# Conv stage of a hybrid decoder step: float32 projection replaced by a three-term f32r one, sixteen of the 31 taps moved to TensorE

## The chip, the core and the metric

The kernel runs on one core of a Trainium2 chip. The metric is the time of one execution on the device, in microseconds (us). PE is TensorE, DVE is VectorE, ACT is ScalarE, POOL is GpSimd and SP is SyncE. PSUM is the memory that PE writes; SBUF is the memory that all engines read.

## What is computed

One step of a two-layer decoder trunk on 512 prompt positions and 8 x 4 sample positions (544 columns), width 1024. Layer 0 is attention and experts, layer 1 a convolution module and experts. Only the convolution module is touched:

```
a = h @ w_pw1 + b_pw1                               # 1024 -> 2048
u = a[..., :1024] * sigmoid(a[..., 1024:])
ext = concatenate([hist, u], axis=1)                # 30 earlier positions
c = depthwise_conv(ext, w_dw, width 31) + b_dw      # one filter of 31 taps a channel
c = silu(layer_norm(c, ln_g, ln_b))
y = c @ w_pw2 + b_pw2
```

## The kernel before, in words

Channels lie on the 128 partitions, positions along the free axis. So the stage works in 8 channel blocks of 128 channels (k = 0 to 7). `conv_stage` writes one program for each engine, in one `nc.Block()`; each engine works through its own list in order, and semaphores tie the lists together. What each engine does for block k:

- PE: `value(k)` and `gate(k)` are the two halves of the projection, each 8 (input blocks) x 2 (column halves of 272) float32 matmuls, 16 in all. The trace holds two records for each float32 matmul, one a pass. Behind them come the taps of block k-1: 3 float32 matmuls of 512 columns against a diagonal matrix (L1244). At the end of the stage block 7 gets ten more of these (L1251), and the channel sums for the layer norm follow (L1279).
- ACT: `sigmoid(k)` (L1293), and 8 taps as products in SBUF (L1304).
- DVE: `glu(k)` (L1344, L1346, L1351) makes u, then 20 taps, one `tensor_scalar` (L1358) and `scalar_tensor_tensor` (L1366), each adding u times a tap to an accumulator in PSUM. Then two additions put the parts together (L1378, L1381).
- POOL: `samples(k)` convolves the 32 sample positions (L1399, L1405, L1406, L1407), and `add(k)` sums the products of ACT in SBUF (L1416).
- SP: the weights of the next `value` and `gate` into `wring`, 512 KB each.

`value(k+1)` overwrites the PSUM banks that `glu(k)` reads, and so waits for `u_done`. `semaphores_back()` clears the semaphores and makes all engines meet. The accumulator of a DVE tap is in PSUM, its other operand `shifted(k, j)` in SBUF:

```
acc2 = lambda b: ps[:, 6 + b, :]
o = v.scalar_tensor_tensor(a, shifted(k, j), col(k, V_DW + j), a, ALU.mult, ALU.add)
```

A later stage, `project_back_stage` (w_pw2), already computes its projection in three f32r terms with the class `Columns`: the weights are split into a rounded `high` (ACT, L1026) and the rest `low` (DVE, L1030), the operand into `x_high` (ACT, L1033) and `x_low` (DVE and POOL, L1037), and PE makes high x high, high x low and low x high, 48 matmuls of one pass for a column block (L1059).

Of the kernel before, what the change touches and what calls it, by code (L numbers as in the profile page):

```python
# [15 lines left out]
ACT = mybir.ActivationFunctionType  # L16
AX_X = mybir.AxisListType.X
ds = bass.ds
# [33 lines left out]
PE_TAPS = 3  # L52
ACT_TAPS = 8
END_TAPS = 10
assert ACT_TAPS % 4 == 0

# [38 lines left out]
def hybrid_step(nc, x_prompt, x_sample, cache_k, cache_v, state_conv, w_qkv, w_o, attn_sinks,  # L95
# [21 lines left out]
    with ctx:  # L117
# [1062 lines left out]
        def conv_stage():  # L1180
# [4 lines left out]
            diag = areaS[:, 3584:3584 + 2 * PE_TAPS * P].rearrange("p (b w c) -> p b w c", b=2, w=PE_TAPS)  # L1185
            end_diag = areaC[:, 3072:3072 + END_TAPS * P].rearrange("p (w c) -> p w c", w=END_TAPS)
            end_diag_ready = sem("end_diag_ready")
# [3 lines left out]
            landed = columns_landed["pw1"]  # L1191
            val_done, gate_done = sem("pw1_value_done"), sem("pw1_gate_done")
            sig_done, u_done, diag_ready = sem("sigmoid_done"), sem("u_done"), sem("diag_ready")
            taps_done, conv_done = sem("pe_taps_done"), sem("conv_done")
            product_ready, product_added = sem("product_ready"), sem("product_added")
            hist_copied, u_part = sem("hist_copied"), sem("u_part")
            tap_step, seg_step = sem("tap_step"), sem("seg_step")
# [4 lines left out]
            VEC_STEPS = CW - VEC_FIRST + 1  # L1202
            acc = lambda b: ps[:, 4 + b, :]
            acc2 = lambda b: ps[:, 6 + b, :]
            col = lambda k, n: chan[:, ds(k, 1), n:n + 1].rearrange("p k n -> p (k n)")
            shifted = lambda k, j: u_T[:, ds(k, 1), j:j + NP].rearrange("p k n -> p (k n)")

            with nc.Block() as block:
                @block.sync
                def _(sp):  # L1210
                    sp.dma_start(conv_sample[0, :, 0:HIST - NQ], state_conv[0, :, NQ:HIST]).then_inc(stored, 16)
                    with sp.Fori(1, KT) as k:
                        sp.wait_ge(val_done, k)
                        sp.dma_start(wring[:, 0], columns(w, k * P)).then_inc(landed[0], 16)
                        sp.wait_ge(gate_done, k)
                        sp.dma_start(wring[:, 1], columns(w, k * P + D)).then_inc(landed[1], 16)
                    sp.wait_ge(stored, 16)

                @block.tensor
                def _(pe):  # L1220
# [5 lines left out]
                    mm.then_inc(state_turned, 1)  # L1226

                    def value(k, ready=None):
                        pe.wait_ge(landed[0], 16 * k + 16)
                        after(pe, u_done, 2 * k)  # L1230
                        matmul_block(pe, 0, h_T, ready).then_inc(val_done, 1)

                    def gate(k):
                        pe.wait_ge(landed[1], 16 * k + 16)
                        after(pe, sig_done, k)
                        matmul_block(pe, 1, h_T).then_inc(gate_done, 1)

                    def taps(k, b, early, final=False):
                        pe.wait_ge(diag_ready, k + 1)
                        pe.wait_ge(u_done, 2 * k + 2)  # L1240
                        if not early:
                            pe.wait_ge(conv_done, k - 1)
                        for j in range(PE_TAPS):
                            mm = pe.matmul(acc(b), diag[:, b, j, :],  # L1244
                                           u_T[:, ds(k, 1), j:j + NP].rearrange("p k n -> p (k n)"),
                                           start=(j == 0), stop=(j == PE_TAPS - 1 and not final))
                        if final:
                            pe.wait_ge(end_diag_ready, END_TAPS)
                            for j in range(END_TAPS):
                                at = CW - END_TAPS + j  # L1250
                                mm = pe.matmul(acc(b), end_diag[:, j, :], u_T[:, k, at:at + NP],  # L1251
                                               start=False, stop=(j == END_TAPS - 1))
                        mm.then_inc(taps_done, 1)

                    value(0, scaled)
                    gate(0)
                    for k in (1, 2):
                        value(k)
                        gate(k)
                        if k == 1:  # L1260
                            pe.wait_ge(hist_ready, 1)
                        taps(k - 1, (k - 1) % 2, True)
                    with pe.Fori(1, 3) as i:
                        for j in (1, 2):
                            k = 2 * i + j
                            value(k)
                            gate(k)
                            taps(k - 1, (j - 1) % 2, False)
                    value(7)
                    gate(7)  # L1270
                    taps(6, 0, False)
                    taps(7, 1, False, True)

# [1057 lines left out]
```

## Time and profile before

| what | value |
|---|---|
| median of 3 runs | 1121.34 us (1120.1 to 1122.06) |
| the profiled execution | 1121.12 us, its span 1119.4 us |
| PE, DVE, ACT, POOL busy | 949.4, 428.6, 317.7, 324.8 us |
| conv stage in the span | 547.4 to 718.4 us |
| layer norm stage | 718.6 to 731.0 us |

The page cuts the span in 40 slices of 28 us. The stage lies in slices 20 to 26; there PE is busy nine tenths and more in most slices, DVE and POOL between five and eight. Elsewhere (experts above all) the program is not changed.

### The profile page before, as it was taken

What the parts mean: (1) busy time and instruction counts of PE and PEld (TensorE: products, weight loads), DVE (VectorE), ACT (ScalarE), POOL (GpSimd) and SP (SyncE); (2) the same over time, 40 slices, a digit from 0 to 9 for tenths busy, and PEclk for the clock granted to TensorE, in tenths of its full rate; (3) what the DMA queues carried; (4) which work ended last, traced back from release to release, by engine and by line L of the source; (5) the groups of instructions that cost most, each with busy time, mean ns of one, the idle gap of its engine ahead of it and who ended that gap; (6) DMA issues with size and microseconds to landing.
All of it is one profiled execution on the core that took longest, in us unless ns stands there. A gap on an engine that the chain in (4) does not pass through costs nothing. (4 is left out here: it accounts for less than half of the span.)

```text
span 1119.4 us, 18104 instructions
## 1 busy us (share of the span) xinstructions
PE 949.4 (85%) x6500; PEld 677.4 (61%) x6500; DVE 428.6 (38%) x993; ACT 317.7 (28%) x664; POOL 324.8 (29%) x467
## 2 busy tenths in 40 slices
PE   6999988968998877884799999769859987878867
PEld 5978878845555544542577776459745554544535
DVE  5167763263111111113409899862551111111115
ACT  6266652132111111112324434262311111111103
POOL 0800000014333222221058888220033333222120
PEclk8999999978999898996799999889969999889898
DMA  8421112696999999956222210125859999999924
GB/s 235 155 51 39 39 39 58 249 405 213 418 416 416 418 416 419 419 220 212 65 67 64 58 56 19 42 63 191 366 204 392 415 416 419 417 419 418 391 85 191
DMA packets 105507, 268.65 MB, mean 240 GB/s; under 512 B 33355, under 2 KB 71579, under 8 KB 80810
## 3 DMA queue, kind: packets, MB, share of 16 engines
q1 hardware_dynamic: 92950, 249.29, 57.8%
q0 software_dynamic: 11424, 17.87, 4.4%
q8 instruction: 44, 0.72, 0.3%
q10 hardware_dynamic: 1060, 0.53, 0.2%
q14 instruction: 29, 0.24, 0.1%
HBM read 266.13 MB, written 27.45 MB: 262 GB/s over the span
## 5 line engine op out<-in xcount | busy, mean ns | idle before, releaser
L1787 PE MATMUL ps<-ring,areaB 128*64 128x256 f32 x672 | 174.8, 419 | 36.4 <-DMA ring<-in_w_up 17.0
L1821 DVE COPY areaB<-ps 128x512 f32<-128x512 f32 x66 | 45.6, 691 | 378.5 <-PE ps L1804 378.5
L1788 PE MATMUL ps<-ring,areaB 128*64 128x256 f32 x672 | 175.1, 420 | 0.0
L1787 PEld LDWEIGHTS ps<-ring,areaB 128*64 128x64 f32 x672 | 98.0, 151 | 91.9 <-issue 33.5
L1833 POOL DMA_INDIRECT pair_rows<-areaB,idx x66 | 67.8, 1027 | 277.4 <-DVE areaB L1821 266.5
L1007 PE MATMUL ps<-h_T,wring 128*128 128x272 f32 x512 | 120.6, 397 | 4.7 <-DVE h_T L997 2.7
L1007 PEld LDWEIGHTS ps<-h_T,wring 128*128 128x128 f32 x512 | 97.6, 192 | 29.4 <-issue 6.6
L1812 ACT ACTIVATE v_rows<-ps 128x256 f32<-128x256 f32 x66 | 25.3, 383 | 295.3 <-PE ps L1788 295.3
L1788 PEld LDWEIGHTS ps<-ring,areaB 128*64 128x64 f32 x672 | 98.1, 151 | 0.0
L1366 DVE SCALAR_TENSOR_TENSOR ps<-areaB,chan,ps 128x512 f32<-128x512 f32 x142 | 95.0, 748 | 0.3
L1828 POOL DMA_INDIRECT areaC<-h_rows,idx x66 | 68.6, 1039 | 56.2 <-issue 45.7
L1809 ACT ACTIVATE areaB<-ps 128x512 f32<-128x512 f32 x66 | 39.4, 597 | 149.3 <-PE ps L1779 149.3
L1804 PE MATMUL ps<-ring,areaB 128*64 128x512 f32 x336 | 79.8, 593 | 1.4 <-DVE areaB L1818 1.4
L1416 POOL TENSOR_TENSOR areaC<-areaC 128x512 f32<-128x512 f32 x56 | 71.2, 1271 | 6.9
L1779 PEld LDWEIGHTS ps<-ident,areaC 128*128 128x128 f32 x264 | 28.8, 145 | 63.9 <-issue 48.7
L453 PE MATMUL ps<-mix_x_high,w_halves_A 128*128 128x272 f32 x320 | 60.1, 299 | 6.5 <-DVE w_halves_A L816 6.5
L1587 POOL IOTA areaS<- 128x10 f32 x2 | 0.3, 158 | 223.7 <-POOLq L115 172.4
L1787 PE MATMUL ps<-h_T,areaB 128*64 128x256 f32 x192 | 48.7, 412 | 13.0 <-issue 11.8
L1787 PE MATMUL ps<-areaA,areaB 128*64 128x256 f32 x192 | 48.9, 413 | 11.3 <-issue 8.9
L1779 PE MATMUL ps<-ident,areaC 128*128 128x128 f32 x264 | 45.1, 295 | 14.1 <-DMA areaC<-h_rows,idx 14.1
L1059 PE MATMUL ps<-x_high,w_halves_C 128*128 128x272 f32 x256 | 47.0, 298 | 10.8 <-POOL x_low L1037 9.8
L631 PE MATMUL ps<-o_high,w_halves_A 128*128 128x272 f32 x256 | 53.0, 300 | 3.7 <-DVE o_low L949 2.2
(342 smaller groups left out, 1749.4 us busy)
## 6 DMA issues: line engine op xcount, KB each, us to landing
ring<-in_w_gate SPq DMA_DIRECT2D x40, 1024.0 KB, 22.8
ring<-in_w_up SPq DMA_DIRECT2D x40, 1024.0 KB, 28.2
ring<-in_w_down SPq DMA_DIRECT2D x40, 1024.0 KB, 27.4
areaA<-in_w_gate SPq DMA_DIRECT2D x12, 1024.0 KB, 23.1
areaA<-in_w_up SPq DMA_DIRECT2D x12, 1024.0 KB, 28.9
wring<-in_w_down SPq DMA_DIRECT2D x12, 1024.0 KB, 28.4
h_T<-in_w_gate SPq DMA_DIRECT2D x12, 1024.0 KB, 23.7
h_T<-in_w_up SPq DMA_DIRECT2D x12, 1024.0 KB, 29.5
```

Of the source, the lines that this page charges most:

```text
L453: mm = pe.matmul(ps[:, bank + c, 0:TH], w[:, s, which, k, :], x[:, k, c * TH:(c + 1) * TH], start=(k == 0 and which == 0 and x is x_high), ...
L631: mm = pe.matmul(ps[:, 2 + n % 2 + 2 * c, 0:TH], w[:, s, which, k, :], o[:, k, c * TH:(c + 1) * TH], start=(k == 0 and which == 0 and o is ...
L1007: mm = pe.matmul(ps[:, 2 * s + c, 0:TH], wring[:, s, k, :], operand[:, k, c * TH:(c + 1) * TH], start=(k == 0), stop=(k == KT - 1))
L1059: mm = pe.matmul(ps[:, 2 * s + c, 0:TH], self.w[:, s, w, k, :], self.x[x][:, k, c * TH:(c + 1) * TH], start=(k == 0 and w == 0 and x == 0) ...
L1366: o = v.scalar_tensor_tensor(a, shifted(k, j), col(k, V_DW + j), a, ALU.mult, ALU.add)
L1416: gp.tensor_tensor(product_sum[:, b], products[:, 0, :] if m == 1 else product_sum[:, b], products[:, m % 4, :], ALU.add).then_inc(product ...
L1779: mm = pe.transpose(ps[:, odd, j * P:(j + 1) * P], rows_in[:, s, j * P:(j + 1) * P], ident[:, :])
L1787: pe.matmul(ps[0:CAP, 2 + odd, 0:F], rows, ring_gate(ws)[:, k, :], start=(k == 0), stop=(k == KT - 1))
L1788: mm = pe.matmul(ps[CAP:P, 2 + odd, 0:F], rows, ring_up(ws)[:, k, :], start=(k == 0), stop=(k == KT - 1))
L1804: mm = pe.matmul(ps[c * CAP:(c + 1) * CAP, 5 + odd, :], hid_T[:, s, k, :], ring_down(ws)[:, k, c * HALF:(c + 1) * HALF], start=(k == 0), s ...
L1828: return gp.indirect_dma_start(rows_in[:, s, :], None, h_half_rows, bass.IndirectOffsetOnAxis(idx[:, s:s + 1], 0), bounds_check=2 * T - 1, ...
L1833: return gp.indirect_dma_start(pair_half_rows, bass.IndirectOffsetOnAxis(idx[:, RING + s:RING + 1 + s], 0), rows_out[:, s, :], None, bound ...
```

## The change

It does the following, all in `conv_stage` but for the last three points.

- The projection uses `Columns`: 48 f32r matmuls in place of 16 float32 ones for each `value` and `gate`; for each of them ACT makes `high` and DVE `low` of the weights; before block 0 ACT makes `x_high` of all of h_T, and DVE and POOL four blocks of `x_low` each.
- Sixteen taps go to PE. `load_quads` copies u, by DMA from SBUF to SBUF, so that 4 time shifts of 32 channels lie on the 128 partitions; a matmul with 128 rows and 32 output columns then does 4 taps for 32 channels. 4 (`QUADS`) x 4 (channel groups) float32 matmuls of 512 columns make the block. The 16 copies of a block are issued by SP (8) and ACT (8).
- The weights of these matmuls are made by POOL, `weigh(k)`, a 128x512 `tensor_tensor`, from tap columns that 128 small matmuls at the start of the stage turn into place (L1245 in the new file).
- ACT keeps 6 taps, DVE 9 (two `tensor_scalar`, seven `scalar_tensor_tensor`); POOL adds five products in place of seven. DVE's accumulators `acc_vec` are in SBUF now, two of them, and `finish(k)` puts the parts together one block later in three additions.
- The channel sums of block k-3 run behind the taps of block k-1, inside the loop.
- The loops over k are written out, the banks of the sums change, and `semaphores_back()` stands once more, between the layer norm and w_pw2.

```diff
-            products = areaC[:, 0:2048].rearrange("p (b n) -> p b n", b=4)
-            product_sum = areaC[:, 2048:3072].rearrange("p (b n) -> p b n", b=2)
-            VEC_FIRST = PE_TAPS + ACT_TAPS
+            products = scratch[:, 8320:8320 + 2048].rearrange("p (b n) -> p b n", b=4)
+            product_sum = scratch[:, 10368:11392].rearrange("p (b n) -> p b n", b=2)
+            acc_vec = scratch[:, 11392:13440].rearrange("p (b i n) -> p b i n", b=2, i=2)
+            VEC_FIRST = 4 * QUADS + ACT_TAPS
...
+                def load_quads(eng, k, shifts):
+                    eng.wait_ge(u_done, 2 * k + 2)
+                    after(eng, taps_done, k - 1)
+                    for i in shifts:
+                        for g in range(4):
+                            eng.dma_start(u_quads[32 * i:32 * i + 32, k % 2, g, :],
+                                          u_T[32 * g:32 * g + 32, k, i:i + UQ]).then_inc(quads_landed[k % 2], 16)
...
+                    def taps(k):
+                        pe.wait_ge(tap_weights_ready, k + 1)
+                        pe.wait_ge(quads_landed[k % 2], 16 * 16 * (k // 2 + 1))
+                        after(pe, conv_done, k - 1)
+                        for w4 in range(QUADS):
+                            for g in range(4):
+                                mm = pe.matmul(acc(k % 2)[32 * g:32 * g + 32, :], tap_weights[:, k % 2, g, w4, :],
+                                               u_quads[:, k % 2, g, 4 * w4:4 * w4 + NP], start=(w4 == 0), stop=(w4 == QUADS - 1))
+                        mm.then_inc(taps_done, 1)
...
+                    value(0)
+                    pe.wait_ge(tap_cols_kept, 1)
+                    pe.wait_ge(hist_ready, 1)
+                    gate(0)
+                    for k in range(1, KT):
+                        value(k)
+                        gate(k)
+                        taps(k - 1)
+                        if k >= 3:
+                            sums(k - 3)
+                    taps(KT - 1)
+                    for k in range(KT - 3, KT):
+                        sums(k)
...
+                    for k in range(KT):
+                        if k + 1 < KT:
+                            cols.high(act, 0, k + 1)
+                        sigmoid(k)
+                        if k + 1 < KT:
+                            cols.high(act, 1, k + 1)
+                        load_quads(act, k, (2, 3))
+                        multiply(k)
...
+                    def taps(k):
+                        v.wait_ge(u_done, 2 * k + 2)
+                        steps = Steps(v, tap_step, VEC_OPS * k)
+                        after(v, conv_done, k - 1)
+                        for j in range(VEC_FIRST, CW):
+                            a = acc_vec[:, k % 2, (j - VEC_FIRST) % 2, :]
+                            if j < VEC_FIRST + 2:
+                                steps.done(v.tensor_scalar(a, shifted(k, j), col(k, V_DW + j), None, ALU.mult))
                             else:
+                                steps.wait_before_last()
+                                steps.done(v.scalar_tensor_tensor(a, shifted(k, j), col(k, V_DW + j), a, ALU.mult, ALU.add))
...
+                    for k in range(KT):
+                        if k + 1 < KT:
+                            cols.low(v, 0, k + 1)
+                        glu(k)
+                        if k + 1 < KT:
+                            cols.low(v, 1, k + 1)
+                        taps(k)
+                        if k >= 1:
+                            finish(k - 1)
+                    finish(KT - 1)
...
+                    weigh(0)
+                    for k in range(KT):
+                        if k + 1 < KT:
+                            weigh(k + 1)
                         samples(k)
+                        add(k)
```

DVE's list inside the loop, before, at the end of one block: the last of nineteen tap additions, which read `areaB` (u, in SBUF) and `ps` (PSUM) and write `ps`, and the two final additions (`areaC` holds POOL's sum, `areaA` the result, both SBUF).

```order
L1366 SCALAR_TENSOR_TENSOR ps<-areaB,chan,ps 128x512
L77 REGISTER_ALU
L1377 REGISTER_ALU
L1378 ISA
L1378 SCALAR_TENSOR_TENSOR areaA<-ps,chan,areaC 128x512
L77 REGISTER_ALU
L1381 TENSOR_TENSOR areaA<-ps,areaA 128x512
```

DVE's list inside the loop, after, one whole block: `finish` of the block before the last (L1366, L1369, L1370), `low` of the next value's weights (L1028), `glu`, `low` of the next gate's weights, nine taps. `ring` and `areaA` are SBUF.

```order
L1366 SCALAR_TENSOR_TENSOR ring<-ring,chan 128x512
L1369 TENSOR_TENSOR areaA<-ps,ring 128x512
L1370 TENSOR_TENSOR areaA<-areaA,ring 128x512
L1028 TENSOR_TENSOR pw_halves<-wring,pw_halves 128x1024
L1339 SCALAR_TENSOR_TENSOR areaB<-ps,chan,areaS 128x272
L1341 SCALAR_TENSOR_TENSOR areaB<-ps,chan,areaS 128x8x4
L1346 SCALAR_TENSOR_TENSOR areaB<-ps,chan,areaS 128x240
L1028 TENSOR_TENSOR pw_halves<-wring,pw_halves 128x1024
L1356 TENSOR_SCALAR ring<-areaB,chan 128x512 x2
L1359 SCALAR_TENSOR_TENSOR ring<-areaB,chan,ring 128x512 x7
```

The tap additions have fallen from nineteen to seven, their accumulator has moved from `ps` to `ring`, and two `low` of 1024 elements have come in.

POOL's list for the first block, before:

```order
L1399 TENSOR_TENSOR areaS<-areaB,chan 128x8x31 x4
L1405 TENSOR_TENSOR areaS<-areaS 128x32x15
L1405 TENSOR_TENSOR areaS<-areaS 128x32x8
L1405 TENSOR_TENSOR areaS<-areaS 128x32x4
L1405 TENSOR_TENSOR areaS<-areaS 128x32x2
L1406 TENSOR_TENSOR areaA<-areaS 128x32
L1407 TENSOR_TENSOR areaA<-areaA,chan 128x32
L1416 TENSOR_TENSOR areaC<-areaC 128x512 x7
```

And after, one block inside the loop, with `weigh` (L1392) at its head:

```order
L1392 TENSOR_TENSOR areaS<-areaS 128x512
L1403 TENSOR_TENSOR areaS<-areaB,chan 128x8x31 x4
L1409 TENSOR_TENSOR areaS<-areaS 128x32x15
L1409 TENSOR_TENSOR areaS<-areaS 128x32x8
L1409 TENSOR_TENSOR areaS<-areaS 128x32x4
L1409 TENSOR_TENSOR areaS<-areaS 128x32x2
L1410 TENSOR_TENSOR areaA<-areaS 128x32
L1411 TENSOR_TENSOR areaA<-areaA,chan 128x32
L1420 TENSOR_TENSOR ring<-ring 128x512 x5
```

POOL does the same samples, two additions fewer and one `weigh` more; every one of its operations reads SBUF in both lists.

## Rows read from the trace of the kernel before

**Rows 1.** Timeline of PE: start, us, engine, line, out<-in, count

```profile
604.99 14.93 PE L1007 MATMUL ps<-h_T,wring 128*128 128x272 f32 x64
...
674.53 14.91 PE L1007 MATMUL ps<-h_T,wring 128*128 128x272 f32 x64
...
703.01 6.58 PE L1279 MATMUL ps<-areaA,ones 128*128 128x272 f32 x28
...
716.17 2.18 PE L1279 MATMUL ps<-areaA,ones 128*128 128x272 f32 x4 [6.58 <-DVE areaA L1381]
```

**Rows 2.** Timeline of DVE and of POOL in one block of the loop

```profile
605.09 0.75 DVE L1358 TENSOR_SCALAR ps<-areaB,chan 128x512 f32 x1 [0.16 <-PE ps L1244]
605.75 12.60 DVE L1366 SCALAR_TENSOR_TENSOR ps<-areaB,chan,ps 128x512 f32<-128x512 f32 x19
...
605.56 2.57 POOL L1399 TENSOR_TENSOR areaS<-areaB,chan 128x248 f32 x4 [2.15 <-DVE areaB L1351]
...
612.07 9.76 POOL L1416 TENSOR_TENSOR areaC<-areaC 128x512 f32<-128x512 f32 x7
```

**Rows 3.** Lines of the loop: nanoseconds min/median/max of one

```profile
L1366 DVE SCALAR_TENSOR_TENSOR ps<-areaB,chan,ps x142: 744/747/756, 588.6 to 713.9; 128x512 f32<-128x512 f32 x142
L1416 POOL TENSOR_TENSOR areaC<-areaC x56: 1261/1270/1283, 576.4 to 706.7; 128x512 f32<-128x512 f32 x56
```

**Rows 4.** Timeline of PE in the w_pw2 projection

```profile
750.25 0.51 PE L1059 MATMUL ps<-x_high,w_halves_C 128*128 128x272 f32 x2 [0.41 <-DVE w_halves_C L1030]
...
762.39 0.71 PE L1103 MATMUL ps<-areaB,ones 128*64 128x256 f32 x4
763.03 0.52 PE L1059 MATMUL ps<-x_high,w_halves_C 128*128 128x272 f32 x2
```

**Rows 5.** Timeline of PE: float32 matmuls of 128, 64 and 32 columns

```profile
694.42 8.75 PE L1251 MATMUL ps<-areaB,areaC 128*128 128x512 f32 x20
504.86 1.89 PE L1804 MATMUL ps<-ring,areaB 128*64 128x512 f32 x8
167.50 1.10 PE L587 MATMUL ps<-ring,h_T 128*32 128x64 f32 x64
```

**Rows 6.** Timelines of DVE and POOL at the start of w_pw2

```profile
735.02 1.36 DVE L1130 TENSOR_TENSOR areaA<-areaA,areaS 128x544 f32<-128x544 f32 x2
736.30 1.22 DVE L1030 TENSOR_TENSOR w_halves_C<-wring,w_halves_C 128x1024 fp32r<-128x1024 f32 x1
737.39 1.33 POOL L1037 TENSOR_TENSOR x_low<-areaA,x_high 128x544 fp32r<-128x544 f32 x1 [29.40 <-ACT x_high L1033]
737.43 1.87 DVE L1130 TENSOR_TENSOR areaA<-areaA,areaS 128x544 f32<-128x544 f32 x1
743.56 0.71 DVE L1130 TENSOR_TENSOR areaA<-areaA,areaS 128x544 f32<-128x544 f32 x1
743.79 1.69 POOL L1037 TENSOR_TENSOR x_low<-areaA,x_high 128x544 fp32r<-128x544 f32 x1 [1.37 <-ACT x_high L1033]
```

**Rows 7.** Timeline near the start of the conv stage

```profile
556.56 2.34 DVE L1333 COPY areaB<-ps 128x480 f32<-128x480 f32 x4
570.18 14.90 PE L1007 MATMUL ps<-h_T,wring 128*128 128x272 f32 x64 [1.97 <-DVE areaB L1351]
```

**Rows 8.** Stretches at that start: us, busy of each engine, granted clock

```profile
549.30:551.90 2.60, 0.00 (x0) 0.01 (x1) 2.56 (x3) 0.37 (x1) 0.00 (x0) 0.89 0.38 164
551.90:555.00 3.10, 3.08 (x8) 2.38 (x9) 3.10 (x5) 0.00 (x0) 0.00 (x0) 0.54 0.00 0
```

**Rows 9.** DMA issues on ACT's queue (ns min/median/max), and landing of 512 KB

```profile
L320 ACTq DMA_DIRECT2D wring<-in_w_qkv x2: 418/468/518, 1.4 to 1.9; - x2
wring<-in_w_pw SPq DMA_DIRECT2D x24, 512.0 KB, 3.9
```

**Rows 10.** Timeline on either side of a `semaphores_back()`

```profile
531.91 1.65 DVE L2203 TENSOR_TENSOR x_T<-ps,x_T 128x1024 f32<-128x1024 f32 x2
535.01 1.20 ACT L980 ACTIVATE areaS<-x_T 128x544 f32<-128x544 f32 x2 [5.35 <-PEq L115]
```

More of the change, by code:

```diff
@@ L1230, in value @@
+                    mm.then_inc(tap_cols_turned, 1)
+                    def value(k):
                         after(pe, u_done, 2 * k)
-                        matmul_block(pe, 0, h_T, ready).then_inc(val_done, 1)
+                        cols.multiply(pe, 0, k, first=k == 0)
                     def gate(k):
-                        pe.wait_ge(landed[1], 16 * k + 16)
                         after(pe, sig_done, k)
[L1236 to L1252, printed above, removed]
-                        mm.then_inc(taps_done, 1)
@@ L1255, in _ @@
[L1255 to L1268, printed above, removed]
@@ new lines, in _ @@
+                    act.wait_ge(tap_cols_turned, 1)
+                    nc.scalar.activation(areaS[:, 3584:3584 + KT * 4 * QUADS], ps[:, 3, 0:KT * 4 * QUADS], ACT.Copy).then_inc(tap_cols_kept, 1)
+                    for k in range(KT):
+                        act.wait_ge(scaled, k + 1)
+                        cols.x_high(h_T, k)
+                    cols.high(act, 1, 0)
+                    for k in range(KT):
+                        if k + 1 < KT:
[5 more added lines that the diff above has]
+                        multiply(k)
@@ L1327, in _ @@
                     v.wait_ge(inverted, 1)
[L1328 to L1329 removed]
+                    cols.x_lows(v, h_T, lambda k: scale_row(v, V_MIX + 1, scaled, k))
+                    v.tensor_reduce(mask, ident[:, :].rearrange("p (i c) -> p c i", i=4), AX_X, ALU.add).then_inc(mask_ready, 1)
                     v.wait_ge(state_turned, 1)
@@ L1368, in conv @@
-                    def conv(k, b, last):
-                        if not last:
-                            glu(k + 1)
-                        steps = Steps(v, tap_step, k * VEC_STEPS)
-                        if not last:
-                            v.wait_ge(taps_done, k + 1)
-                        taps(k, b, range(VEC_FIRST, CW - END_TAPS if last else CW), steps, own=last)
-                        steps.wait()
-                        out = c_T[:, ds(k, 1), 0:NP].rearrange("p k n -> p (k n)")
-                        v.wait_ge(product_added, (ACT_TAPS - 1) * (k + 1))
-                        steps.link(v.scalar_tensor_tensor(out, acc2(b), col(k, V_BDW), product_sum[:, b], ALU.add, ALU.add))
-                        if last:
-                            v.wait_ge(taps_done, k + 1)
-                        v.tensor_tensor(out, acc(b), out, ALU.add).then_inc(conv_done, 1)
@@ L1390, in _ @@
+                    for k in range(KT):
+                        if k + 1 < KT:
[7 more added lines that the diff above has]
+                    finish(KT - 1)
                 @block.gpsimd
                 def _(gp):
+                    for k in range(0, KT, 2):
+                        cols.x_low(gp, h_T, k)
```

179 lines of the change are left out of this document (77 added, 102 removed).

## Prediction

> **What bounds the kernel now.** I read the page first: PE is busy 85% of the span and nine tenths or more in most slices of the conv stage. The stretches of the loop say the same, so I took PE's timeline there. A block of 64 records (32 float32 matmuls, two passes each) takes 14.93 us and the next ones follow with the taps between: from 604.99 to 674.53 four blocks pass, 17.4 us each [rows 1]. DVE is close behind, a tap every 0.66 us (12.60 less one of 0.75, over 18), and POOL needs 6.5 us for the samples (605.56 to 612.07) and 1.42 us for each addition (9.76 less one of 1.27, over 6), 16.3 us in all [rows 2, 3]. So before the change three engines are all within two microseconds of the bound. Behind the last projection (674.53 plus 14.91 is 689.4) the stage still takes to 718.35, 28.9 us, most of it DVE and POOL finishing blocks 6 and 7, as PE's 6.58 us of idling on DVE before its last sums shows [rows 1].
>
> **PE after the change.** In w_pw2 two column blocks of 48 f32r matmuls take 762.39 less 750.25, 12.14 us, at the full clock [rows 4]. That replaces 14.93. The new taps are 16 float32 matmuls of 32 output columns, 32 passes. A full pass of 512 columns takes 0.43 us (8.75 less the last 0.6 us, over 19) [rows 5]. Eight passes on two halves of the array take 1.89 us where one after the other would be 3.4. The 32-column form stands there only with 64 columns streaming: 64 records start within 0.9 us, 14 ns each, where one pass of 64 columns alone is 54 ns, so 3.8 of them run at once [rows 5]. I take 32 x 0.43 / 4, 3.4 us, and 0.3 for entering and leaving this form (762.39 to 763.03 is 0.64 for 0.5 us of work, [rows 4]). The bound above is twofold as in the middle row, 6.9 us. The sums are 4 passes of 0.235 us (6.58 over 28, [rows 1]), 0.9 us. PE's block: 12.1 + 3.7 + 0.9 = 16.7 us, 0.7 less than before.
>
> The Trainium skill, page "TensorE: Matmul & The Clock Gate", section "Measured speedup vs the span model", gives 2.38 for three column tiles and 3.07 for four row tiles. By 3.07 the taps would take 4.5 us, an estimate from that page, and PE's block 17.8. No row here has 32-column matmuls with 512 streaming.
>
> **DVE and POOL, each alone.** DVE: two `low` of 1.22 us [rows 6], glu about 1.2, nine taps of 0.66, three additions of 0.7: 11.7 us, well under PE. POOL: `weigh` 1.3 us (a 128x512 operation like L1416, [rows 3]), samples 6.5, five additions of 1.42: 14.9 us, also under PE.
>
> **DVE and POOL together: the step that decides.** At the start of w_pw2 two DVE additions with both operands in SBUF take 1.36 us together, 0.71 for one. The same addition takes 1.87 us when it starts 0.04 us behind POOL's L1037, and ends 0.58 us after POOL does (739.30 against 738.72). The other way round, POOL's 1.33 us operation becomes 1.69 when it starts behind a DVE one, and ends 1.21 us after DVE (745.48 against 744.27) [rows 6]. So they exclude each other, and alternate. In the conv stage before, DVE's taps have one operand in SBUF and one in PSUM, and there the spread of 142 taps is 744 to 756 ns and of POOL's 56 additions 1261 to 1283: no conflict [rows 3]. The change moves DVE's accumulator to SBUF. Of DVE's operations of a block eleven now read two operands in SBUF: 7 taps, 2 of `finish`, 2 `low`. No row has a `scalar_tensor_tensor` beside a busy POOL; I take it to behave as the `tensor_tensor` does, which has the same two reads.
>
> The Trainium skill, page "SBUF — State Buffer", section "SBUF: two separate sides", has this as a rule: DVE with two SBUF inputs and a POOL operation that reads SBUF take a shared pair of ports exclusively. By that rule the taps are caught too; the trace agrees for `tensor_tensor`.
>
> The price: when a DVE tap comes between two POOL additions, the pair takes 0.6 + 1.15 = 1.75 us where POOL alone goes on every 1.42, so POOL loses 0.33. A `low` takes 0.5 us more, so POOL loses 0.84. POOL is busy almost without a pause, so nearly all collide: 9 x 0.33 + 2 x 0.84 = 4.7 us a block. POOL's block becomes 14.9 + 4.7 = 19.6 us, over PE's 16.7 and over the 17.4 of before. DVE's eleven operations each wait for one POOL operation of about 0.7 us on average: 11.7 + 7 is under 19. POOL is the new bound. The bounds of the price: no loss at all (0), and DVE's whole durations added (9 x 0.66 + 2.44, less the 0.15 us pause between POOL's additions eleven times), 6.8 us.
>
> **The start.** Before, value(1) starts at 570.18, 1.97 us after gate(0) [rows 7]. Now DVE must do, from 550.95 on (when the reciprocal ends) and before gate(0): eight scalings and four `x_low` of 0.71, two `low` of 1.22, the mask 0.3, the 2.34 of history copies [rows 7] and a memset of 0.3: 13.9 us, so 564.9. It waits 1.4 us for the first `x_high`, which ACT starts only after the 128 small turning matmuls (their rows land about 3 us after 547.4; 256 records of 14 to 18 ns), and three of POOL's four 1.33 us conversions stop it for 1.2 us each. Gate(0) starts at 569.9. PE has then idled about 3 us; after its 2.6 us of idling at 549.3 the granted clock of the next stretch was 0.54, that is 1.2 GHz [rows 8], so I add 0.8 us to the 6.1 of gate(0). Then 1.97: value(1) starts at 578.7, 8.5 us late. Bounds: 5 without collisions, 11 with more cold clock.
>
> **The rest of the stage.** From there POOL's list alone: eight times samples and additions 13.6, six `weigh` left at 1.3, seven blocks of loss 4.7 and a last one of 3.0: 108.8 + 7.8 + 35.9 = 152.5. So block 7 is added at 731.2. DVE's `finish(7)` takes 2.1 and the last sums 1.1: 734.4 against 718.35, 16 us late. The added `semaphores_back()` stands for about 1.1 us (533.56 to 535.01 is 1.45 [rows 10], a plain block end 0.3 to 0.4). The span of before lies 1.7 us below its own time, 1121.12, which is 0.2 below the median. 1121.1 + 16 + 1.1 = **1138 us**.
>
> **What I cost at nothing.** The copies: eight issues on ACT at 0.42 to 0.52 us are 4 us, landing at most 3.9 us later [rows 9], 8 us after u is done, and PE needs them after value and gate of the next block, 12 us. SP's eight queue behind the next weights, which wait for DVE's `low` and are early. If they took 5 us more, PE would wait for the rest. ACT's `high`, sigmoid, issues and six products come to 11 us; the last two products wait for POOL's first addition, and `high` and the next sigmoid stand behind them, so ACT passes POOL's delay on to DVE and PE. That is late next, inside the 19.6.
>
> **The rivals.**
> - *DVE's taps do not exclude POOL* (only `tensor_tensor` would, or the cost is small). Then PE sets the loop: value(1) at 575.2, two blocks of 15.8, four of 16.7, 12.1 for the last projection: 685.8. POOL then needs 2 + 13.6, `finish` 2.1, sums 1.1: 704.6, 13.7 us early; with the barrier 1108.5, faster. It decides if POOL loses under 1.5 us a block. For it: nothing in the trace; against it: the rows above. Chance 0.15.
> - *The collisions cost their full length*, 6.8 us: 2.1 x 7.5 more, 1154 us. Against it: the measured ends (0.58 and 1.21 us, both shorter than one operation). Chance 0.09.
> - *The 32-column taps run twofold*: PE's block is 20.2, over POOL's 19.6; 4 us on top, 1142. Chance 0.04.
> - *The losses and the shorter tail cancel* (POOL loses 2 us a block, start 5 late): about 1120 us. Chance 0.05.
> - The forecast, 1126 to 1148 around 1138: chance 0.67.
>
> A measurement of this kernel can tell about 0.2% from no change. **The range** takes in the forecast's and reaches to 1120 and 1150. Faster 0.17 (the first rival and a part of the fourth), same 0.03, slower 0.80.
>
> **What would show it.** POOL's operations in the loop between 1.3 and 2 us instead of 1.27 steady, DVE's `ring` taps 1.2 to 1.9 us with the two `tensor_scalar` ones unharmed, the distance of value blocks 18 to 20 us with PE idle before each value waiting for `glu`, f32r pairs of blocks at 12.1 us, taps at 3.4 to 3.7. If POOL's additions stay at 1.27 us, I am wrong and the time falls.

## The result, and the profile after

| kernel | median | runs | ratio to before, 95% interval |
|---|---|---|---|
| before | 1120.72 us | 4, 1116.42 to 1122.06 | |
| changed | 1145.95 us | 4, 1141.47 to 1147.11 | 1.0224 [1.0184, 1.0264] |

The change makes the kernel 2.2% slower (1.8 to 2.6%). 1138 us was forecast, with a range of 1120 to 1150. The profiled execution took 1146.87 us, its span 1145.1.

In the page of the changed kernel (busy time, share of the span, instructions) PE has less to do than before, DVE and POOL more:

```profile
PE 942.6 (82%) x7200; PEld 685.9 (60%) x7200; DVE 451.5 (39%) x944; ACT 316.2 (28%) x639; POOL 358.4 (31%) x463
```

Stretches from one value block to the next (us, busy time of PE, weight loads, DVE, ACT and POOL, granted clock, DMA share, GB/s) answer to [rows 1]:

```profile
622.12:641.64 19.52, 17.00 (x133) 13.72 (x133) 17.68 (x18) 6.39 (x9) 18.48 (x17) 1.00 0.43 110
641.64:661.12 19.48, 18.52 (x132) 15.23 (x132) 17.64 (x18) 6.39 (x9) 18.44 (x17) 0.91 0.44 110
661.12:680.60 19.48, 17.00 (x132) 13.72 (x132) 17.64 (x18) 6.39 (x9) 18.44 (x17) 1.00 0.44 110
```

A block takes 19.5 us, where 17.4 was before. PE has 17.0 us of work in it at the full clock and idles 2.5; POOL is busy 18.4, and the rest are the pauses between its operations. POOL's timeline over one block, against [rows 2]:

```profile
635.18 8.80 POOL L1420 TENSOR_TENSOR ring<-ring 128x512 f32<-128x512 f32 x5
643.95 1.22 POOL L1392 TENSOR_TENSOR areaS<-areaS 128x512 f32<-128x512 f32 x1
645.13 4.13 POOL L1403 TENSOR_TENSOR areaS<-areaB,chan 128x248 f32<-128x248 f32 x4
649.34 4.36 POOL L1409 TENSOR_TENSOR areaS<-areaS 128x480 f32<-128x480 f32 x4
653.78 0.59 POOL L1410 TENSOR_TENSOR areaA<-areaS 128x32 f32<-128x32 f32 x1
654.45 0.24 POOL L1411 TENSOR_TENSOR areaA<-areaA,chan 128x32 f32<-128x32 f32 x1
654.64 8.83 POOL L1420 TENSOR_TENSOR ring<-ring 128x512 f32<-128x512 f32 x5
```

No row carries an idle time: POOL never waits, 654.64 less 635.18 is the period. The four multiplications of the samples took 2.57 us before [rows 2]; they take 4.13. DVE beside it:

```profile
641.51 1.34 DVE L1028 TENSOR_TENSOR pw_halves<-wring,pw_halves 128x1024 fp32r<-128x1024 f32 x1
642.77 2.69 DVE L1356 TENSOR_SCALAR ring<-areaB,chan 128x512 f32<-128x512 f32 x2
645.38 8.15 DVE L1359 SCALAR_TENSOR_TENSOR ring<-areaB,chan,ring 128x512 f32<-128x512 f32 x7
...
658.26 1.86 DVE L1028 TENSOR_TENSOR pw_halves<-wring,pw_halves 128x1024 fp32r<-128x1024 f32 x1 [1.80 <-ACT pw_halves L1024]
...
660.62 0.45 DVE L1346 SCALAR_TENSOR_TENSOR areaB<-ps,chan,areaS 128x240 f32<-128x240 f32 x1
```

Seven taps take 8.15 us, 1.16 each; they took 0.66 [rows 2]. ACT and PE show how POOL's lateness travels:

```profile
641.62 5.28 ACTq L1216 DMA_DIRECT2D ring<-areaB  x8
646.99 2.56 ACT L1301 ACTIVATE ring<-areaB,chan 128x512 f32<-128x512 f32 x4 [6.67 <-issue]
655.95 1.34 ACT L1301 ACTIVATE ring<-areaB,chan 128x512 f32<-128x512 f32 x2 [6.39 <-POOL ring L1420]
657.19 1.04 ACT L1024 ACTIVATE pw_halves<-wring 128x1024 fp32r<-128x1024 f32 x1
...
641.64 0.73 PE L1057 MATMUL ps<-conv_x_high,pw_halves 128*128 128x272 f32 x2 [2.51 <-DVE areaB L1346]
```

POOL's first addition (654.64) frees a product buffer, ACT's last two products start at 655.95, `high` follows at 657.19, DVE's `low` at 658.26, `glu` ends at 661.07, and PE starts the next value at 661.12. It has idled 0.96 us there, because its own block ran at a granted clock of 0.91; at the full clock it is the 2.5 us of the row above. The start of the stage, against [rows 7, 8]:

```profile
556.05 2.73 PE L1245 MATMUL ps<-ident,ring 31*32 31x4 f32 x191 [4.96 <-DMA ring<-in_w_dw]
560.05 1.03 PE L1245 MATMUL ps<-ident,ring 31*32 31x4 f32 x65 [1.28 <-issue]
563.54 0.79 PE L1057 MATMUL ps<-conv_x_high,pw_halves 128*128 128x272 f32 x2 [2.45 <-POOL conv_x_low L1035]
576.16 0.49 PE L1057 MATMUL ps<-conv_x_high,pw_halves 128*128 128x272 f32 x2 [2.92 <-DVE areaB L1333]
586.24 0.52 PE L1057 MATMUL ps<-conv_x_high,pw_halves 128*128 128x272 f32 x2 [2.30 <-DVE areaB L1346]
...
562.55 1.42 DVE L1035 TENSOR_TENSOR conv_x_low<-h_T,conv_x_high 128x544 fp32r<-128x544 f32 x1 [5.70 <-ACT conv_x_high L1031]
```

Value(0) starts at 563.54, gate(0) at 576.16 and value(1) at 586.24. So value(1) starts 37.0 us after the stage does (549.21); before it was 22.8 (570.18 less 547.4). Below, the length of the stage is DVE's from its first instruction to the first copy of the layer norm: 171.3 us before, 192.7 changed.

### The profile page after: what moved, and what is told of

Same layout as the page of the kernel before. It is cut to its first block and busy times, and to the rows that moved or that the text cites. A ratio compares the mean times of both kernels' runs of the same rounds, so it can differ in the third digit from the quotient of the medians.

```text
span 1145.1 us, 18961 instructions
## 1 busy us (share of the span) xinstructions
PE 942.6 (82%) x7200; PEld 685.9 (60%) x7200; DVE 451.5 (39%) x944; ACT 316.2 (28%) x639; POOL 358.4 (31%) x463
## 5 line engine op out<-in xcount | busy, mean ns | idle before, releaser
L1790 PE MATMUL ps<-ring,areaB 128*64 128x256 f32 x672 | 172.5, 415 | 37.7 <-issue 20.1
L1791 PE MATMUL ps<-ring,areaB 128*64 128x256 f32 x672 | 172.8, 416 | 0.0
L1057 PE MATMUL ps<-conv_x_high,pw_halves 128*128 128x272 f32 x512 | 93.6, 304 | 20.1 <-DVE areaB L1346 13.4
L1057 PEld LDWEIGHTS ps<-conv_x_high,pw_halves 128*128 128x128 f32 x512 | 78.2, 201 | 24.6 <-DVE areaB L1346 16.3
L1782 PEld LDWEIGHTS ps<-ident,areaC 128*128 128x128 f32 x264 | 28.8, 145 | 64.0 <-issue 48.7
L1359 DVE SCALAR_TENSOR_TENSOR ring<-areaB,chan,ring 128x512 f32<-128x512 f32 x56 | 65.3, 1233 | 0.0
L1420 POOL TENSOR_TENSOR ring<-ring 128x512 f32<-128x512 f32 x40 | 62.8, 1569 | 4.6
L1301 ACT ACTIVATE ring<-areaB,chan 128x512 f32<-128x512 f32 x48 | 31.2, 713 | 99.9 <-issue 51.9
L1790 PE MATMUL ps<-areaA,areaB 128*64 128x256 f32 x192 | 47.1, 402 | 12.7 <-issue 10.1
```

The lines of the kernel that those rows point to most:

```text
L1057: mm = pe.matmul(ps[:, 2 * s + c, 0:TH], self.w[:, s, w, k, :], self.x[x][:, k, c * TH:(c + 1) * TH], start=(k == 0 and w == 0 and x == 0) ...
L1359: steps.done(v.scalar_tensor_tensor(a, shifted(k, j), col(k, V_DW + j), a, ALU.mult, ALU.add))
L1420: gp.tensor_tensor(product_sum[:, k % 2], products[:, (n - 1) % 4, :] if m == 1 else product_sum[:, k % 2], products[:, n % 4, :], ALU.add ...
L1790: pe.matmul(ps[0:CAP, 2 + odd, 0:F], rows, ring_gate(ws)[:, k, :], start=(k == 0), stop=(k == KT - 1))
L1791: mm = pe.matmul(ps[CAP:P, 2 + odd, 0:F], rows, ring_up(ws)[:, k, :], start=(k == 0), stop=(k == KT - 1))
```

## The experiments

Each shared its chip with runs of the kernel before (median 1121.21 us for e1 to e4, 1120.45 for e5 to e8, 1121.37 for e10 and e9). "Block" is the distance from one value block to the next inside the loop. Medians are of 4 to 10 executions; columns 4 to 6 are read from one profiled execution each.

| run | median | ratio [95%] | value(1) after start | block | stage |
|---|---|---|---|---|---|
| changed | 1145.95 | 1.0224 [1.0184, 1.0264] | 37.0 | 19.5 | 192.7 |
| e1_acc_psum | 1116.89 | 0.9962 [0.9942, 0.9981] | 37.3 | 15.8 | 167.7 |
| e2_acc_one_sbuf | 1142.63 | 1.02 [1.0165, 1.0236] | 37.6 | 19.5 | 191.9 |
| e3_start | 1140.87 | 1.0163 [1.0115, 1.021] | 36.0 | 19.5 | 191.7 |
| e4_issues_sp | 1143.75 | 1.0204 [1.0169, 1.024] | 36.6 | 19.6 | 192.1 |
| e5_start_turns | 1167.3 | 1.0434 [1.0408, 1.046] | 45.0 | 19.5 | 200.8 |
| e6_psum_start | 1143.29 | 1.0202 [1.0182, 1.0221] | 45.0 | 15.8 | 173.3 |
| e7_psum_start_five | 1139.85 | 1.0173 [1.0157, 1.0188] | 45.0 | 15.8 | 169.7 |
| e8_two_dve_taps | 1127.57, one run | | 37.2 | 16.7 to 17.2 | 175.0 |
| e10_start_order | 1132.23 | 1.0108 [1.008, 1.0137] | 26.8 | 19.5 | 182.4 |
| e9_all | 1103.52 | 0.9847 [0.9824, 0.987] | 26.7 | 15.8 | 152.9 |

### The accumulator's place: e1_acc_psum and e2_acc_one_sbuf

Both keep one chain of nine taps in place of two; `finish` has two additions then, and the layer norm's sums run at the end of the stage, in banks 0 and 1. They differ in one line (the comments name the run):

```diff
+            acc_vec = lambda b: ps[:, 6 + b, :]                                  # e1
+            acc_vec = lambda b: scratch[:, 11392 + 512 * b:11904 + 512 * b]      # e2
...
-                            a = acc_vec[:, k % 2, (j - VEC_FIRST) % 2, :]
-                            if j < VEC_FIRST + 2:
+                            a = acc_vec(k % 2)
+                            if j == VEC_FIRST:
```

> The nine DVE taps accumulate in one chain in a PSUM bank (6 or 7) instead of two in SBUF; the channel sums go back to banks 0 and 1 and to the end of the stage to free these banks. Port theory: of DVE's operations in a block only the two of 1024 elements that split the weights still read two SBUF operands, so POOL loses about 1.7 us a block in place of 4.7: its additions go back to 1.27 us, the distance of value blocks from 19.5 to 16.5 to 17 us, the time to about 1126. Rival, the copies or ACT's eight issues set the distance: it stays at 19.5 us and the time at 1146.

> The control of e1: the same instruction lists, one chain and the sums at the end, but the accumulator stays in SBUF. Port theory: POOL still loses 4 to 5 us a block, distance 19 to 19.5 us, time 1143 to 1147. Rival (it is the one chain, the final additions or the moved sums that gain in e1, not the place): the same time as e1.

Measured: 1116.89 and 1142.63 us. 25.7 us hang on the memory in which nine instructions a block keep their accumulator (a tenth, the first addition of `finish`, reads it). No run separates reading it from writing it. e1 gained 9 us more than forecast: with the channel sums out of the loop PE's block is 15.8 us, where 16.5 to 17 was expected. The lines of the tap and of the first sample operation (nanoseconds min/median/max), first with the accumulator in PSUM:

```profile
L1358 DVE SCALAR_TENSOR_TENSOR ps<-areaB,chan,ps x64: 754/756/757, 589.3 to 704.5; 128x512 f32<-128x512 f32 x64
L1400 POOL TENSOR_TENSOR areaS<-areaB,chan x32: 664/684/1602, 587.6 to 701.3; 128x248 f32<-128x248 f32 x32
```

and in SBUF:

```profile
L1358 DVE SCALAR_TENSOR_TENSOR ring<-areaB,chan,ring x64: 751/1063/1632, 586.7 to 727.0; 128x512 f32<-128x512 f32 x64
L1400 POOL TENSOR_TENSOR areaS<-areaB,chan x32: 871/1131/1597, 584.7 to 722.5; 128x248 f32<-128x248 f32 x32
```

With PSUM every tap takes 754 to 757 ns, as steady as in [rows 3]. Alone a tap in SBUF is as fast (751, the minimum). POOL's block in e1:

```profile
637.23 1.05 POOL L1389 TENSOR_TENSOR areaS<-areaS 128x512 f32<-128x512 f32 x1
638.24 2.60 POOL L1400 TENSOR_TENSOR areaS<-areaB,chan 128x248 f32<-128x248 f32 x4
640.92 3.07 POOL L1406 TENSOR_TENSOR areaS<-areaS 128x480 f32<-128x480 f32 x4
...
644.60 8.61 POOL L1417 TENSOR_TENSOR ring<-ring 128x512 f32<-128x512 f32 x5
...
705.73 6.96 POOL L1417 TENSOR_TENSOR ring<-ring 128x512 f32<-128x512 f32 x5
```

Against the changed kernel's block 3.5 us are gone. 3.0 of them lie in `weigh` and the samples (1.22 to 1.05, 4.13 to 2.60, 4.36 to 3.07), which ran beside DVE's nine taps: 0.33 us for each tap. Another 0.33 lies in L1410 (0.59 to 0.26), which ran beside the first addition of `finish`, and 0.2 in the five additions (8.8 to 8.6), which ran beside its last one. That one reads SBUF twice in the changed kernel and is slowed too, from 693 ns alone to 1578:

```profile
L1370 DVE TENSOR_TENSOR areaA<-areaA,ring x8: 693/1578/1586, 615.9 to 738.7; 128x512 f32<-128x512 f32 x8
```

Otherwise the five additions run beside the two `low`, which read SBUF twice in both kernels. In the last block of e1, which has no `low` left, five take 6.96, so the two `low` cost POOL 1.65 us. In e1 no row of PE's timeline in the loop has an idle time; taps of two blocks stand 15.82 us apart (617.17 and 632.99), that is 12.14 and the 3.64 of the taps.

### The start's rows: e3_start

The tap rows are loaded in the stage ahead, and SP waits for the history only before the first copies.

```diff
-                    sp.dma_start(tap_rows, w_dw[0]).then_inc(tap_rows_landed, 16)
...
-                    sp.wait_ge(hist_ready, 1)
...
+                        if k == 0:
+                            sp.wait_ge(hist_ready, 1)
                         load_quads(sp, k, (0, 1))
...
+        norm_stage("mix1", lambda sp: sp.dma_start(scratch[0:CW, 11392:12416], w_dw[0]).then_inc(tap_rows_landed, 16))
```

> Only the start: the rows of taps are loaded one stage earlier, during the norm, and SP no longer waits for the history before it loads the weights of block 1. Theory of the start: the 128 small matmuls waited until 6.8 us into the stage for these rows, and the split of block 1's weights waited for their load, so value(1) starts about 6.5 us earlier and the loop's distance stays 19.5 us: about 1139.5. Rival (DVE's list alone sets the start): less than 2 us.

1140.87 us, and value(1) only 1 us earlier. PE's small matmuls begin at once, and then PE stands still with nothing shown that it waits for:

```profile
551.52 1.76 PE L1245 MATMUL ps<-ident,ring 31*32 31x4 f32 x191
558.75 1.03 PE L1245 MATMUL ps<-ident,ring 31*32 31x4 f32 x65 [5.47 <-issue]
```

"issue" means that the profile shows nothing that PE waited for. The last 65 records end 10.0 us after the stage's start, where it was 11.9 with the late rows. So the rows' landing was only a part of the cause, and value(1) gains what the rival said. The median is 5 us lower, but the four executions spread from 1134.14 to 1147.56 us and the profiled one is the slowest of them: the times don't tell e3 from the changed kernel, and the stage is 1.0 us shorter.

### Who issues the copies: e4_issues_sp

```diff
-                        load_quads(sp, k, (0, 1))
+                        load_quads(sp, k, (0, 1, 2, 3))
...
-                        load_quads(act, k, (2, 3))
```

> All 16 copies of u are issued by SP, none by ACT, which is freed of 5.3 us a block. Port theory: ACT waits for POOL's first addition anyway, so the distance stays at 19.5 us; SP needs some 10 us for 16 issues, so the taps may start late, hidden in PE's idle time: 1145 to 1147. Rival, ACT's chain is the bound: the distance falls by 3 us or more and the time to 1128 or less.

1143.75 us, within the interval of the changed kernel. ACT's 5.3 us of issuing are gone, and it waits instead: one block shows `[10.45 <-POOL ring L1419]` where it was 6.39, and 0.93 us for the next weights, which now stand behind 16 issues on SP. The block is 19.6 us long. ACT's queue was not the bound.

### DVE's taps taken away: e8_two_dve_taps

Seven of the nine DVE taps are left out, so the output lacks them.

```diff
-            VEC_OPS = CW - VEC_FIRST
+            VEC_OPS = 2
...
-                        for j in range(VEC_FIRST, CW):
+                        for j in range(VEC_FIRST, VEC_FIRST + 2):
```

> The changed kernel with seven of VectorE's nine taps left out (its output lacks them). Theory (GpSimd's list is 14.9 us long alone and 19.5 us only because VectorE's taps hold the access that both need): a block takes the tensor engine's 12.1 + 3.7 + 1.2 = 17.0 us, so 1146 - 7 x 2.5 = 1128 us, and GpSimd's multiplications of 248 elements are back near 0.7 us. Rival (GpSimd's operations are this slow by themselves in this layout): 19.5 us a block, 1146 us.

1127.57 us in its one execution. PE's records in its loop:

```profile
632.54 3.64 PE L1263 MATMUL ps<-ring,areaS 128*32 128x512 f32 x32
636.11 1.18 PE L1271 MATMUL ps<-areaA,ones 128*128 128x272 f32 x4
649.28 3.64 PE L1263 MATMUL ps<-ring,areaS 128*32 128x512 f32 x32
```

649.28 less 632.54 is 16.74 us a block, with the sums in it and PE busy all the time. POOL's sample sums are short again (3.06 us for L1409, 4.36 in the changed kernel); what stands beside the two remaining `tensor_scalar`, the additions of `finish` and the `low` is not. So the four multiplications still take 3.69 us and not the 2.8 that was expected, and POOL's own list is 17.15 us long (621.67 to 638.82), a little over PE's: the last blocks take 17.1 and 17.2 us.

### A start that made it worse: e5_start_turns and e6_psum_start, e7_psum_start_five

To have fewer small matmuls I loaded the tap rows four times side by side:

```diff
+        norm_stage("mix1", lambda sp: [sp.dma_start(scratch[0:CW, 4096:8192].rearrange("p (q i c) -> p q i c", i=4, c=32)[:, :, i, :],
+                                                     w_dw[0].rearrange("j (q c) -> j q c", c=32)).then_inc(tap_rows_landed, 16) for i in range(4)])
...
-                            at = 4 * QUADS * k + QUADS * g
-                            for i in range(4):
-                                mm = pe.matmul(ps[32 * i:32 * i + 32, 3, at:at + QUADS], tap_rows[:, k * P + 32 * g:k * P + 32 * g + 32],
-                                               ident[0:CW, i:i + 4 * QUADS - 3:4], start=True, stop=True)
+                            at = 4 * QUADS * (4 * k + g)
+                            mm = pe.matmul(ps[:, 3, at:at + 4 * QUADS],
+                                           tap_rows[:, k * 4 + g, :, :].rearrange("p i c -> p (i c)"),
+                                           ident[0:CW, 0:4 * QUADS], start=True, stop=True)
...
-                    pe.wait_ge(hist_ready, 1)
```

> The changed kernel with its accumulators left in SBUF, and its start redone: the tap rows are loaded in the stage before, each four times side by side, so that 32 small matmuls turn them instead of 128; the tensor engine no longer waits for the history before gate(0). Theory (the start is the term that was sized too small, because ScalarE's x_high copies stand behind the turned taps, which wait for rows and then 5.5 us for the small matmuls' own instructions): x_high starts some 6.5 us earlier, gate(0) another 2.9 us, the period of a block stays 19.5 us, so 1137 us. Rival (the stall on instructions only moves to the projection's own code): 2 to 3 us, 1143 us.

> One accumulator in PSUM as in e1_acc_psum, the start of e5_start_turns, and the layernorm sums of blocks 0 to 5 placed ahead of taps(7), where the tensor engine stands idle 5.2 us. Theory: PE sets a block's 15.8 us there and the start moves everything behind it: 1116.9 less 9 for the start less 2 at the end, so 1106 us. Rival (the stall on instructions only moves): 1112 to 1114 us.

> As e6_psum_start with five instead of six taps on ScalarE and GpSimd and ten on VectorE. Theory (PE's 15.8 us of matmuls set a block, and GpSimd's list of 15.9 us only ties with it): the period stays at 15.8 us, the last additions end 1.4 us sooner, so 1 us below e6_psum_start or the same within what can be told. Rival (GpSimd's additions still set the block): no faster than PE anyway, so the rival shows in the trace alone, as GpSimd idle time before its samples that e6_psum_start lacks. If VectorE's longer list became the bound, a block would take more than 15.8 us and the time would rise.

e5 took 1167.3 us, 21 us more than the changed kernel, and e6 1143.29: in both the theory and the rival missed. e7 took 1139.85. DMA between 500 and 620 us of e5, in 40 slices of 3 us, and PE:

```profile
GB/s 77 5 47 27 325 416 415 345 214 232 189 17 14 14 13 14 14 14 14 14 14 14 14 155 226 85 5 0 0 0 0 0 6 169 0 54 131 191 285 54
DMA packets 12816, 11.46 MB, mean 96 GB/s; under 512 B 4721, under 2 KB 10865, under 8 KB 12795
```

```profile
561.02 3.27 PE L1237 MATMUL ps<-ident,areaA 120*128 120x120 f32 x16 [18.84 <-PEq L967]
570.88 13.83 PE L1244 MATMUL ps<-ident,ring 31*128 31x16 f32 x64 [6.58 <-DMA ring<-in_w_dw]
```

The four transfers are 3968 pieces of 128 bytes, 0.5 MB, and the DMA engines move 14 GB/s for some 36 us. SP, which issues them in the stage before, is held by the issuing alone:

```profile
531.43 28.81 SPq L2302 DMA_DIRECT2D ring<-in_w_dw  x4
```

The stage starts when every engine is through with the one before. PE was, at 542.2 us; SP's issues ended at 560.24, and the stage starts 0.78 us later. So PE waited 18.84 us where it waits 1.26 in the changed kernel, 17.6 us lost, and another 6.6 for the rows. In e6 and e7 the same four issues take 29.0 and 28.9 us, and the stage again starts 0.8 us behind them; e3's one transfer of the same rows took 0.27 us to issue. And the 64 records that were to replace 256 take 13.8 us, 216 ns each, where the 256 took 3.8 us without the pause.

e6 (1143.29) and e7 (1139.85) carry the same start, and still tell two things by comparison. e6 minus e5 is 24.0 us for the accumulator in PSUM and the sums of blocks 0 to 5 ahead of taps(7). e7 differs from e6 in one number, `ACT_TAPS` 5 for 6. Its blocks are as long, 15.8 us, and POOL now waits for PE in each:

```profile
658.90 1.05 POOL L1392 TENSOR_TENSOR areaS<-areaS 128x512 f32<-128x512 f32 x1 [2.07 <-PE ps L1263]
```

So PE was the bound there and POOL, whose list in e6 is 15.9 us long, had only kept pace. e7 was expected to gain 1 us or nothing and gained 3.4; the 3.6 us of stage that e7 gains lie behind the last projection, where POOL has an addition less to do.

### The order of the queues: e10_start_order and e9_all

e10 is the changed kernel with e3's early rows, ACT's copy of the turned taps moved behind its eight `x_high`, and PE's wait ahead of gate(0) dropped; e9 adds to this e1's PSUM accumulator, the earlier sums and `ACT_TAPS` 5.

```diff
-                    act.wait_ge(tap_cols_turned, 1)
-                    nc.scalar.activation(areaS[:, 3584:3584 + KT * 4 * QUADS], ps[:, 3, 0:KT * 4 * QUADS], ACT.Copy).then_inc(tap_cols_kept, 1)
                     for k in range(KT):
                         act.wait_ge(scaled, k + 1)
                         cols.x_high(h_T, k)
+                    act.wait_ge(tap_cols_turned, 1)
+                    nc.scalar.activation(areaS[:, 3584:3584 + KT * 4 * QUADS], ps[:, 3, 0:KT * 4 * QUADS], ACT.Copy).then_inc(tap_cols_kept, 1)
...
-                    pe.wait_ge(hist_ready, 1)
```

> One accumulator in PSUM (e1_acc_psum), five taps on ScalarE and GpSimd, the layernorm sums of blocks 0 to 5 ahead of taps(7), and the start reordered: the 128 small matmuls as in the changed kernel, the tap rows loaded in the stage before by one transfer, ScalarE's copy of the turned taps after its eight x_high copies instead of before them, no wait for the history ahead of gate(0). Theory (the start is lost on the order of the engines' queues, and the transfers of 128 bytes were what made e5 and e6 slow): gate(0) 7 us earlier than in e1_acc_psum, 3 us less at the end as e7 showed against e6, so 1105 us. Rival (the instruction stall of the tensor engine holds value(0) anyway): 1111 to 1113 us.

> The changed kernel with its accumulators in SBUF and only the start reordered as in e9_all. Theory: value(0) runs through without waiting for x_high, gate(0) starts 7 us earlier, a block stays at 19.5 us: 1139 us. Rival: what the start gives back is lost again, because the tensor engine's clock stays low through value(0) and gate(0): 1143 us.

Measured: 1103.52 us for e9, as forecast, and 1132.23 for e10, 7 us below its theory. e10 gains 13.7 us on the changed kernel, its stage 10.3, all of it ahead of value(1): PE and ACT at its start:

```profile
545.24 1.76 PE L1245 MATMUL ps<-ident,ring 31*32 31x4 f32 x191
551.86 1.03 PE L1245 MATMUL ps<-ident,ring 31*32 31x4 f32 x65 [4.87 <-issue]
552.82 0.82 PE L1057 MATMUL ps<-conv_x_high,pw_halves 128*128 128x272 f32 x2
570.23 0.53 PE L1057 MATMUL ps<-conv_x_high,pw_halves 128*128 128x272 f32 x2 [1.87 <-DVE areaB L1345]
...
547.88 1.35 ACT L1031 ACTIVATE conv_x_high<-h_T 128x544 fp32r<-128x544 f32 x2 [3.37 <-DVE h_T L995]
```

The stall of 4.9 us is still there, but ACT no longer stands behind it: the first `x_high` begins 4.4 us after the stage does, not 12.1 (561.33 less 549.21). Value(0) begins 9.4 us after the stage does (552.82) where it was 14.3 (563.54), 4.9 us gained; e3, which has the rows early but ACT's copy in its old place, gained 1.8 of them. Then PE goes on from value(0) into gate(0) without the wait for the history, 2.9 us in the changed kernel: no idle time over 0.6 us stands between value(0)'s start and gate(0), which runs from about 562 to 568 at the full clock. The stretch of e10's gate(0), and under it that of the changed kernel's, which comes after 2.92 us of idling (the granted clock is the third number from the end):

```profile
565.00:570.00 5.00, 3.35 (x27) 3.14 (x25) 1.80 (x4) 1.61 (x2) 0.00 (x0) 1.00 0.06 16
```

```profile
575.00:580.00 5.00, 3.84 (x20) 3.87 (x21) 0.94 (x3) 0.00 (x0) 0.56 (x1) 0.69 0.48 139
```

e9 in the loop:

```profile
604.87:620.69 15.82, 15.82 (x129) 13.04 (x128) 13.24 (x18) 5.90 (x8) 12.87 (x16) 1.00 0.52 136
```

PE is busy 15.82 of 15.82 us, DVE 13.2, POOL 12.9. e9 is 1.5% faster than the kernel before (1.3 to 1.8%), its stage 18.4 us shorter. This is the version to keep.

## Why the prediction was right, and where it was off

The direction and the mechanism were right, and the result lies in the range; the centre was 8 us low. By its own steps:

- **PE's block.** Forecast 12.1 + 3.7 + 0.9 = 16.7. A block of e8 in which PE does not idle has 16.74; the taps take 3.64 us for 32 passes, 3.7 forecast, and without the sums a block is 15.82 (e1). The rival of twofold taps is out, and the other estimate for the taps, 4.5 us by a factor of 3.07, is not what this kernel shows either.
- **POOL's block.** 14.9 alone and 4.7 lost was forecast, 19.6; 19.5 was measured. The parts, from e1 (15.94 us from one `weigh` to the next): 14.3 alone, where `weigh` is 1.05 and not 1.3; 1.65 for the two `low`, forecast 1.7; and 3.5 for the taps and `finish`, forecast 3.0. The sum held to 0.1 us because two errors of half a microsecond met, and that was luck. (DVE's eleven waits of 0.7 us make 7.7 and not 7; nothing hangs on it, DVE is busy 17.6 of the 19.5 us.)
- **"With the two `tensor_scalar` ones unharmed"** was wrong, and is the half microsecond that was missing. The nine of "9 x 0.33" were seven taps and two additions of `finish`; the two `tensor_scalar` were counted at nothing. Eleven collide, at 0.33 us for a tap, as priced. The two read one tensor, but from SBUF into SBUF:

```profile
L1356 DVE TENSOR_SCALAR ring<-areaB,chan x16: 487/1272/1507, 587.2 to 717.9; 128x512 f32<-128x512 f32 x16
```

  Alone one takes 487 ns (into PSUM it was 750, [rows 2]), beside POOL 1272 in the median. The Trainium skill has what I had missed: page "VectorE: DVE Perf Modes", section "Mode 2×_2P — use both read ports for one tensor", says that such an operation with one input tensor, in SBUF on both sides, reads it through both ports at once and gives two results a cycle. The Trainium skill, page "SBUF — State Buffer", section "SBUF: two separate sides", counts an operation in a mode with two ports among those that take the shared pair. The trace agrees: 487 ns is 0.65 of 750, and the slowing is there.
- **The rival "DVE's taps do not exclude POOL"** was tested as e1, where they do not. It gave 1108.5 us, with value(1) 5 us late; e1 has it 14.5 late, which makes 1118, and took 1116.9. So the loop was costed about rightly in that case too, though e1 also has the channel sums at the end and not in the loop.
- **The start** is the term that was sized too small: value(1) was to be 8.5 us late and was 14.2 late (37.0 less 22.8). The step that failed is "It waits 1.4 us for the first `x_high`": DVE waited 5.70, 4.3 more. The rows landed 6.8 us after their issue (549.21 to 556.05), not 3, and the 256 records took 5.0 us with a pause of 1.28. Another 1.2 us lie behind gate(0), from whose start value(1) came 10.1 us later where 8.9 were counted (6.1, 0.8 and 1.97): gate(0) ran 7.8 us (576.16 to 583.94, at a granted clock of 0.69 to begin with), so the clock cost 1.7 us and not 0.8, and the wait for `glu` was 2.30. In e10 that wait is 1.87; there the sigmoid's table load comes ahead of gate(0)'s end, here it stands at 583.11 to 584.39, in the way of the sigmoid. I had seen the small matmuls as short and not asked what stands behind them. e10 gives 10.2 us back: 4.9 ahead of value(0), of which e3 with the early rows gave 1.8, 2.9 for the dropped wait for the history, and most of the rest is the clock.
- **The rest of the stage.** From value(1) to block 7 added 152.5 us were forecast, 151.0 measured (586.24 to 737.22). The tail behind was 4.4 us, not 3.2. Stage: 21.4 us longer, 16 forecast: the start 5.7 too small, the loop 1.5 too large, the tail 1.2 too small.
- **The extra `semaphores_back()`**: 1.74 us from the last instruction to the next one where 0.46 stood, so 1.3, against 1.1. Stage and barrier make 22.7 of the 25.2 us between the medians; the profile's stage also starts 1.8 us later than before (549.21 for 547.4), ahead of all changed code.
- **The signs.** The block of 19.5 us with PE idle, the pairs at 12.1 and the taps at 3.64 came as named. DVE's `ring` taps have a median of 1.17 us, just under the 1.2 to 1.9. POOL's additions are a weak sign: 1.36 us in the median, but 1.30 in e1 too, since the `low` slow them in both. What tells the two apart is `weigh` and the samples.
- **Costed at nothing: the copies.** Right in the loop (e4), though an issue takes 0.66 us and not 0.5. At the end of e1 they show: PE waits 5.16 us before taps(7), since ACT's eight issues of 5.3 us and a landing of 2.1 lie between the last u and those taps.

What stays open: e3 and e10 gained 3 to 4 us more in the median than their stages shrank. That is less than executions of one kernel differ: e3's spread over 13.4 us, and its profile is of the slowest of four; e10's spread over 8.4, and its profile is of the fastest. The stage of e10 starts at 543.5 us, of the changed kernel at 549.2, with the same code ahead but for one load. 4.3 of these 5.7 us are there before that load, at PE's first matmul behind the last expert (519.82 for 524.15). The granted clock differs on the way (from 150 to 160 us it is 1.00 in e10 and 0.83 in the changed kernel); why, no run shows.

## What to carry to other kernels

A gain on the busiest engine can be lost if the operations that pay for it change the memory they use: look, for each operation that is moved or re-homed, at who shares its way to SBUF, and try the accumulators of one engine in PSUM when another engine works in SBUF all the time. That was worth 25.7 us here. Before a stage with a new preparation, write down for each queue what stands behind the preparing instruction; a copy of 0.3 us held up eight copies of the operand here. When an experiment's transfers are in small pieces, look first at how long they hold the queue that issues them, and who waits for that queue.

## What the runs showed that I had not expected

- A `tensor_scalar` of 128x512 float32 from SBUF to SBUF takes 487 ns alone and 1272 beside a busy POOL; into PSUM it took 750.
- 32 float32 passes of 512 columns into 32-column quarters of the array took 3.64 us, 114 ns a pass, where a full pass takes 430 [rows 5]: 3.8 at once.
- Four transfers, 3968 pieces of 128 bytes in all, moved at 14 GB/s, held SP for 28.8 us to issue and made PE wait 17.6 us longer for the next stage; one transfer of the same rows took 0.27 us to issue.
- 256 records of 31x32 by 4 columns took 15 ns each; 64 of 31x128 by 16 took 216.
- PE stopped for 4.9 to 5.5 us inside a run of small matmuls with nothing to wait for in the profile (e3, e9, e10), and for 1.1 to 1.8 where it had been held back by data before. The Trainium skill, page "Runtime: NRT & Kernel Launch", section "Instruction fetch mechanics", says that instructions come in blocks and that crossing into the next costs little; if this pause is such a crossing, which no run here shows, it cost 5 us.
